# Stores of 128 rows, a last weight chunk in two transfers, and identity matrices made on the chip, in a decoder layer on 8 cores

## The chip, the cores and the metric

The kernel runs on all 8 NeuronCores of one Trainium2 chip. Each core computes 64 of the 512 tokens by itself; nothing is exchanged. The metric is the device time of the slowest core in microseconds, as the median of several runs.

## What is computed

One layer on x of 512 x 1024 in float32:

```python
x = x + 0.5 * swiglu(rms_norm(x, ffn1_norm), w_gate1, w_up1, w_down1)      # d_ff = 2816
z = rms_norm(x, mix_norm) @ w_in                # pool group 512 | q 8x64 | k 2x64 | v 2x64
merged = [rms_norm(causal_pool(u)), rms_norm(sliding_window_attention(q, k, v, sinks))]
x = x + merged @ w_out
x = x + 0.5 * swiglu(rms_norm(x, ffn2_norm), w_gate2, w_up2, w_down2)
x = x + sigmoid(rms_norm(x, ple_norm) @ w_ple_gate) * (p @ w_ple_proj)
```

The attention window is 128 tokens, so each core also needs the 128 tokens ahead of its own 64 (a halo) through the first feed-forward part and the mixer.

## The kernel before

**Weights.** Every core reads all weights once, some 85 MB, in chunks of 128 x 1024 float32 (512 KB) that stand in the order of their use in one array. A ring of slots in SBUF receives them; most loads bring two chunks (1 MB, 8 KB for each of the 128 partitions), the first eight and the last six bring one (4 KB for each partition). SyncE issues all loads from one queue in this order: first x with a small table (two DMAs, L364 and L365), then the loop over `LOADS` at L366, in which `load` (L355) waits until the slot is free (`w_used`, counted up by TensorE) and issues the DMA at L361. Ahead of chunk 34 it issues the constants (L368): mask, start scales, the 128 x 128 identity, the fold matrix (identity plus identity shifted by 64), pool weights and this core's p, for each partition 1152 floats.

**First half.** For the first feed-forward part TensorE multiplies weights as the stationary operand in two float32r parts, which ScalarE (L407, L423) and VectorE (L594) make of each chunk; it starts with 20 warm-up matmuls on `ones` (L836). After chunk `C_MIX` the chunks are used in plain float32, as moving operand, through `tile` (L890).

**Who reads identity and fold.** `ident` and `fold` are slices of `consts` (L165). VectorE rounds mask and identity at L648 and L649, after the first part's last chunk. TensorE uses `ident` in `turn` (L829), its transposes, from the mixer on, and at L1016; `fold` stands in `fold_squares` (L1062).

**GpSimd** sets `ones`, `eps` and `stat` at the start (L379 to L381), later adds three squares (L387) and clears `q_diag` (L389).

**The end.** The gate of the last line of the reference uses the last eight chunks (`C_PLE` on). They stand in two K groups of four chunks. Of each four, the first two serve output columns 0 to 255 of each side, the third columns 256 to 383 and the fourth columns 384 to 511 (`PLE_BANKS`). The 1024 output columns of a token are laid over two sides: partitions 0 to 63 of `x_nat` hold columns 0 to 511 of the core's 64 tokens, partitions 64 to 127 hold columns 512 to 1023. `both` (L892) runs one matmul for each side; each float32 matmul shows as two instructions in the trace. As soon as a piece of `PIECES` (256, 128 and 128 columns) is accumulated, ScalarE takes its sigmoid (L572), VectorE multiplies by the projection of p (L803) and adds x (L804), and SyncE stores it with one DMA for each side (L373), so six stores of 64 rows: 1 KB for each row in the first piece, 512 B in the others. SyncE then waits for all of them (L375).

Of the kernel before, what the change touches and what calls it, by code (L numbers as in the profile page):

```python
# [20 lines left out]
ALU = mybir.AluOpType  # L21
# [3 lines left out]
P = 128  # L25
# [8 lines left out]
OWN = SEQ // CORES  # L34
# [7 lines left out]
COLS = 512  # L42

CHUNK = 1024
# [37 lines left out]
CHUNKS = C_PLE + KD  # L82
# [3 lines left out]
def slot_plan():  # L86

    done = {x: C_DOWN1 + i + 1 for i, x in enumerate(DOWN_ORDER)}
    pair_bytes = 2 * 2 * TOK * 4
    free = [(0, i, 2) for i in range(0, RAW_SLOTS, 2)]  # L90
    for e in range(ACT_SLOTS):
        last_pair = ((e + 1) * CHUNK * 4 - 1) // pair_bytes
        free.append((max(done[half, j] for half in range(2) for j in range(last_pair + 1)), RAW_SLOTS + e, 1))
    free += [(C_MIX, RAW_SLOTS + ACT_SLOTS + e, 1) for e in range(HI_LATE)]
    slot, signal, turn, loads, count = [], [], [], [], [0] * (RAW_SLOTS + ACT_SLOTS + HI_LATE)
    while len(slot) < CHUNKS:
        c = len(slot)
        when, i, n = best = min(free)
        free.remove(best)
        singly = n == 2 and (c < SINGLES or c >= CHUNKS - SINGLES_LATE)  # L100
        for k in range(n if singly else 1):
            count[i + k] += 1
            width = 1 if singly else n
            loads.append((c + k, width, when))
            slot += [i + k + j for j in range(width)]
            signal += [i + k] * width
            turn += [count[i + k]] * width
        free.append((c + n, i, n))
    return slot, signal, turn, loads


SLOT, SIGNAL, SLOT_TURN, LOADS = slot_plan()
# [12 lines left out]
NEAR = max(POOL_WINDOWS)  # L125
K_START = K_MASK + TOK
K_IDENT = K_START + G * NEAR
K_POOL_W = K_IDENT + 2 * P
K_PT = K_POOL_W + G * P
CONSTS = K_PT + 2 * OWN  # L130

# [5 lines left out]
def layer(nc, weights, x_in, consts_in, out):  # L137
    es = ExitStack()
    with es:
# [3 lines left out]
        def sem(name):  # L143
            return es.enter_context(nc.semaphore(name))
# [9 lines left out]
        def region(words):  # L154
            end[0] += words * 4
            return end[0] - words * 4

        def at(name, shape, offset, dt=F32):
            return nc.alloc_sbuf_tensor_at(name, shape, dt, offset=offset)

        consts_at = region(CONSTS)
        consts = at("consts", [P, CONSTS], consts_at)
        mask, mask_r = consts[:, K_MASK:K_START], at("mask_r", [P, TOK], consts_at + 4 * K_MASK, F32R)
        start_scale = consts[:, K_START:K_IDENT].rearrange("p (g q) -> p g q", g=G)
        ident, fold = consts[:, K_IDENT:K_IDENT + P], consts[:, K_IDENT + P:K_POOL_W]  # L165
        pool_w = consts[:, K_POOL_W:K_PT].rearrange("p (g n) -> p g n", g=G)
        pt = consts[:, K_PT:CONSTS].rearrange("p (n q) -> p n q", n=2)
        sums_at = region(TOK)
# [9 lines left out]
        raw, lo = [], []  # L178
# [21 lines left out]
        s = at("s", [P, QP, TOK], h_at + 6144)  # L200
# [26 lines left out]
        x_nat = at("x_nat", [P, COLS], h_at)  # L227
# [18 lines left out]
        row_sq = stat[:, 44:48]  # L246

        raw_loaded = [sem(f"raw_loaded{i}") for i in range(len(ring))]
        x_loaded = [sem(f"x_loaded{i}") for i in range(2)]
        consts_loaded = sem("consts_loaded")  # L250
        memsets, mask_rounded = sem("memsets"), sem("mask_rounded")
        w_hi_act, w_lo_dve, w_used = sem("w_hi_act"), sem("w_lo_dve"), sem("w_used")
        h1_hi, h1_ready = sem("h1_hi"), sem("h1_ready")
        first_hi, last_hi = sem("first_hi"), sem("last_hi")
# [31 lines left out]
        ple_gate, out_ready, out_stored = sem("ple_gate"), sem("out_ready"), sem("out_stored")  # L286
# [13 lines left out]
        def raw_ready(c):  # L300

            return raw_loaded[SIGNAL[c]], 16 * SLOT_TURN[c]
# [25 lines left out]
        def side_rows(side):  # L328
            return slice(side * OWN, (side + 1) * OWN)
# [21 lines left out]
        PIECES = (slice(0, GROUP), slice(GROUP, GROUP + P), slice(GROUP + P, COLS))  # L351

        @block.sync
        def _(sp):
            def load(c, n, when):  # L355

                if when:
                    sp.wait_ge(w_used, when)
                src = weights[c * P * CHUNK:(c + n) * P * CHUNK].rearrange("(p n) -> p n", p=P)
                dst = twice[SLOT[c] // 2][:] if n == 2 else raw[SLOT[c]]  # L360
                sp.dma_start(dst, src).then_inc(raw_loaded[SIGNAL[c]], 16)  # L361

            middle = TABLE_ROOM + HALF * TOK
            sp.dma_start(table_x[:, 0:middle], x_in[:, 0:middle]).then_inc(x_loaded[0], 16)  # L364
            sp.dma_start(table_x[:, middle:], x_in[:, middle:]).then_inc(x_loaded[1], 16)  # L365
            for c, n, when in LOADS:  # L366
                if c == RAW_SLOTS:
                    sp.dma_start(consts[:], consts_in).then_inc(consts_loaded, 16)  # L368
                load(c, n, when)
            for n, cols in enumerate(PIECES):  # L370
                sp.wait_ge(out_ready, n + 1)
                for side in range(2):
                    sp.dma_start(out[:, side * COLS + cols.start:side * COLS + cols.stop],  # L373
                                 x_nat[side_rows(side), cols]).then_inc(out_stored, 16)
            sp.wait_ge(out_stored, 2 * 16 * len(PIECES))  # L375

        @block.gpsimd
        def _(pool):
            pool.memset(ones[:], 1.0).then_inc(memsets, 1)  # L379
            pool.memset(eps[:], EPS).then_inc(memsets, 1)  # L380
            pool.memset(stat[:], 1.0).then_inc(memsets, 1)  # L381

            for d in range(1, HALF):
                pool.wait_ge(x1_squared, d + 1)
                if d >= 2:
                    pool.wait_ge(acc_ready, d - 1)
                pool.tensor_tensor(sq_sum[:], sq_sum[:], x1_sq[:, d % HALF, :], ALU.add).then_inc(acc_ready, 1)  # L387
            pool.wait_ge(w_used, C_MIX)
            pool.memset(q_diag[:], 0.0).then_inc(memsets, 1)  # L389
# [186 lines left out]
        def _(dve):  # L576
# [9 lines left out]
            def lo_to(n):  # L586

                for c in range(split[0], min(n, C_MIX)):
                    if c:
                        dve.wait_ge(w_hi_act, c)  # L590
                    else:
                        dve.wait_ge(first_hi, 1)
                        dve.wait_ge(last_hi, 1)
                    nc.vector.tensor_tensor(lo[SLOT[c]][:], raw[SLOT[c]], f32(hi_slot(c)[:]), ALU.subtract)\  # L594
                        .then_inc(w_lo_dve, 1)
                split[0] = max(split[0], n)
# [48 lines left out]

            lo_to(C_MIX)
            dve.wait_ge(consts_loaded, 16)
            nc.vector.tensor_copy(mask_r[:], mask).then_inc(mask_rounded, 1)  # L648
            nc.vector.tensor_copy(ident_r[:], ident).then_inc(mask_rounded, 1)  # L649
            nc.vector.tensor_scalar(neg_sink, gain(SINK, QP), -1.0, None, ALU.mult).then_inc(neg_ready, 1)  # L650
# [157 lines left out]
        def _(pe):  # L808
# [60 lines left out]
            for n, (half, j) in enumerate(DOWN_ORDER):  # L869
                c = C_DOWN1 + n  # L870
# [21 lines left out]
            def both(dst, x, c, col, n, first, last):  # L892

                for side in range(2):
                    ins = tile(dst[side_rows(side), 0:n], x, c, col + side * n, n, first, last)
                return ins


            def own_tokens(part):
# [30 lines left out]
                if part == 0:  # L930
                    ins.then_inc(proj_done, 1)

            pe.wait_ge(hm_ready, HALF)
            own_tokens(0)
            own_tokens(1)
            for k in range(KD):
                c = (C_KV0, C_KV1)[k // HALF]
# [72 lines left out]
            for pair in range(2):  # L1010
                cols = slice(pair * P, (pair + 1) * P)
                ins = turn(bank[D_BANK][:, cols], d_rows[:, cols])
            ins.then_inc(d_done, 1)
            for j in range(HALF):
                for side in range(2):
                    ins = nc.tensor.matmul(bank[ROW_BANK][side_rows(side), j * P:(j + 1) * P], x_t[:, side * HALF + j, OWNS],  # L1016
                                           ident, start=True, stop=True)
# [15 lines left out]
            for k in range(G):  # L1033
                c = C_WP + k
# [14 lines left out]
            for g in range(2):  # L1049
                for n in range(2):  # L1050
                    c = C_WA + 2 * g + n
# [31 lines left out]
            for u in range(3):  # L1083
# [3 lines left out]
                for i, (j, k) in enumerate(unit_uses(u)):  # L1087
# [5 lines left out]
                    c = unit_first(u) + i  # L1093
# [13 lines left out]
            for g in range(2):  # L1107
                for n in range(NF // 2):
                    c = C_DOWN2 + g * (NF // 2) + n
# [13 lines left out]
            for part, ks in enumerate(K_GROUPS):  # L1123
                pe.wait_ge(h3_ready, part + 1)
                for n in range(4):
                    c = C_PLE + HALF * part + n
                    pe.wait_ge(*raw_ready(c))
                    if n < 2:
                        for j in range(2):
                            k = ks[2 * n + j]  # L1130
                            ins = both(bank[PLE_BANKS[0]], h2_f[:, k, :], c, j * COLS, GROUP, k == 0, k == KD - 1)
                    else:
                        for j, k in enumerate(ks):
                            ins = both(bank[PLE_BANKS[n - 1]], h2_f[:, k, :], c, j * GROUP, P, k == 0, k == KD - 1)
                    ins.then_inc(w_used, 1)
                    if part == 0 and n == 1:
                        turn_x(1, x3_ready, x3_turned)
                    if part == 0 and n == 3:
                        fold_squares(1)
# [116 lines left out]
```

## Time and profile before

| | us |
|---|---|
| median of 3 runs | 271.65 (271.36 to 271.97) |
| profiled execution, own time | 270.69 |
| its span (first to last instruction) by the page | 268.8 |
| spans of cores 0 to 4 | 267.3 to 267.9 |
| spans of cores 5 to 7 | 268.7 to 268.9 |
| TensorE matmul busy | 258.8 |
| VectorE busy | 151.3 |
| ScalarE busy | 127.5 |
| GpSimd busy | 2.9 |

A span counts from the first to the last instruction of a core; the time of an execution adds what lies around it. Views of single cores give core 6 a span of 268.9. In tables with one digit for each slice, a digit is the busy share in tenths. "SPq" is the queue of SyncE, in which DMAs are issued; "PEld" is the weight load of TensorE, which overlaps its matmuls.

### The profile page before, as it was taken

How to read it: one execution, taken by the hardware profiler on the slowest of the kernel's cores; microseconds unless marked ns; L12 is line 12 of the kernel's file. 1: busy time of each engine (PE TensorE's matmuls, PEld its weight loads, DVE VectorE, ACT ScalarE, POOL GpSimd, SP SyncE). 2: the span in 40 equal slices, each digit the busy share in tenths (PEclk: the TensorE clock that was granted, in tenths of full speed). 3: DMA queues.
4: the chain of work that ended last, by engine and by line, in shares of the span. 5: the costliest groups of instructions: out<-in, count | busy, mean ns of one | idle time of the engine just before them, and what ended most of it. 6: DMA issues, size and time to landing. Idle time of an engine off the chain costs nothing.

```text
span 268.8 us, 4531 instructions; the slowest of 8 cores (267.3 to 268.9 us)
## 1 busy us (share of the span) xinstructions
PE 258.8 (96%) x1853; PEld 213.2 (79%) x1853; DVE 151.3 (56%) x253; ACT 127.5 (47%) x226; POOL 2.9 (1%) x11
## 2 busy tenths in 40 slices
PE   8699999999999999999999999999999999999983
PEld 8699999999999999999999995676533336666652
DVE  2698998998888888885555256985300101001003
ACT  4887776876767676784444145453203010300031
POOL 0000000000000000000000020000000000000000
PEclk9999999999999999999999999999999999999999
DMA  6999999999999999999999999999999999999931
GB/s 168 312 318 340 340 349 333 329 338 339 343 335 346 317 321 360 332 345 341 344 327 348 341 332 335 324 341 329 334 343 343 331 347 337 336 332 329 338 137 44
DMA packets 14900, 85.85 MB, mean 319 GB/s; under 512 B 1696, under 2 KB 2080, under 8 KB 6816
## 3 DMA queue, kind: packets, MB, share of 16 engines
q1 hardware_dynamic: 14880, 85.56, 95.1%
q8 instruction: 15, 0.25, 0.4%
q14 instruction: 5, 0.04, 0.0%
HBM read 85.29 MB, written 0.26 MB: 318 GB/s over the span
## 4 chain that ended last, share of the span: by engine, by line
PE 77%; DMA 10%; DVE 9%; ACT 1%; issue 1%; SPq 0%; DVEq 0%
PE bank L822 35%; PE bank L890 22%; PE bank L824 16%; DMA twice<-in_weights 10%; DVE lo L594 3%; PE bank L829 1%; DVE window L669 1%; PE bank L976 1%; PE bank L1002 1%; DVE window L678 1%; ACT hi L407 0%; DVE stat L715 0%; DVE gate_up L620 0%; DVE gate_up L625 0%; PE bank L1021 0%
## 5 line engine op out<-in xcount | busy, mean ns | idle before, releaser
L822 PE MATMUL bank<-h,hi 128*128 128x384 f32 x352 | 98.5, 359 | 2.6 <-ACT hi L423 2.3
L594 DVE TENSOR_TENSOR lo<-twice,hi 128x1024 fp32r<-128x1024 f32 x66 | 80.3, 1223 | 15.9 <-ACT hi L407 15.5
L824 PE MATMUL bank<-h,lo 128*128 128x192 f32 x352 | 85.2, 252 | 0.0
L407 ACT ACTIVATE hi<-twice 128x1024 fp32r<-128x1024 f32 x65 | 68.0, 1052 | 17.3 <-PE bank L824 15.8
L822 PEld LDWEIGHTS bank<-h,hi 128*128 128x128 f32 x352 | 65.7, 188 | 3.3 <-ACT hi L423 2.5
L824 PEld LDWEIGHTS bank<-h,lo 128*128 128x128 f32 x352 | 65.7, 191 | 0.0
L822 PE MATMUL bank<-act,hi 128*128 128x384 f32 x176 | 50.1, 359 | 0.0
L890 PE MATMUL bank<-twice,h_f 128*64 128x512 f32 (+4 forms) x292 | 49.0, 450 | 1.0 <-DMA twice<-in_weights 0.6
L824 PE MATMUL bank<-act,lo 128*128 128x192 f32 x176 | 44.1, 250 | 0.0
L890 PEld LDWEIGHTS bank<-twice,h_f 128*64 128x64 f32 (+1 forms) x292 | 22.4, 140 | 22.2 <-issue 18.3
L824 PEld LDWEIGHTS bank<-act,lo 128*128 128x128 f32 x176 | 33.6, 191 | 0.0
L822 PEld LDWEIGHTS bank<-act,hi 128*128 128x128 f32 x176 | 33.1, 188 | 0.0
L791 DVE SCALAR_TENSOR_TENSOR act_nat<-bank,stat,gate_s 128x512 f32<-128x512 f32 (+1 forms) x3 | 2.1, 707 | 33.7 <-PE bank L890 33.7
L436 ACT ACTIVATE part_lo<-bank 128x384 f32<-128x384 f32 x22 | 10.7, 484 | 12.4 <-PE bank L824 12.4
L890 PE MATMUL bank<-twice,act 128*64 128x256 f32 x128 | 15.1, 381 | 0.0
L620 DVE TENSOR_TENSOR gate_up<-bank,part_lo 128x384 f32<-128x384 f32 x22 | 12.2, 555 | 5.1 <-ACT part_lo L436 4.9
L625 DVE TENSOR_TENSOR gate_up<-gate_up,rstd 128x384 f32<-128x384 f32 x22 | 12.3, 558 | 3.5 <-DVE gate_up L620 0.6
L443 ACT ACTIVATE silu<-gate_up 128x192 f32<-128x192 f32 x22 | 8.0, 364 | 11.1 <-DVE gate_up L625 11.1
L890 PEld LDWEIGHTS bank<-twice,act 128*64 128x64 f32 x128 | 9.0, 137 | 4.9 <-issue 0.7
L890 PE MATMUL bank<-raw,h_f 128*64 128x512 f32 (+2 forms) x60 | 12.3, 509 | 0.0
L560 ACT ACTIVATE gate_s<-bank,stat 128x512 f32<-128x512 f32 (+1 forms) x3 | 2.0, 651 | 21.2 <-PE bank L890 21.2
L532 ACT ACTIVATE x_sq<-x_nat 128x256 f32<-128x256 f32 x4 | 1.7, 417 | 19.3 <-DVE x_nat L754 19.3
(150 smaller groups left out, 178.3 us busy)
## 6 DMA issues: line engine op xcount, KB each, us to landing
twice<-in_weights SPq DMA_DIRECT2D x63, 1024.0 KB, 26.6
raw<-in_weights SPq DMA_DIRECT2D x20, 512.0 KB, 20.0
twice<-in_weights SPq DMA_DIRECT2D x14, 512.0 KB, 14.4
consts<-in_consts SPq DMA_DIRECT2D x1, 576.0 KB, 34.2
table_x<-in_x SPq DMA_DIRECT2D x1, 412.0 KB, 3.3
table_x<-in_x SPq DMA_DIRECT2D x1, 384.0 KB, 5.5
out<-x_nat SPq DMA_DIRECT2D x2, 64.0 KB, 2.2
out<-x_nat SPq DMA_DIRECT2D x4, 32.0 KB, 1.9
```

The lines of the kernel that those rows point to most:

```text
L407: nc.scalar.activation(hi_slot(c)[:], raw[SLOT[c]], ACT.Copy).then_inc(w_hi_act, 1)
L436: nc.scalar.activation(part_lo[:], psum[:, 2 * b:2 * b + 2, TOK:2 * TOK], ACT.Copy).then_inc(gu_copied, 1)
L443: nc.scalar.activation(silu[:], gate_up[:, 0, :], ACT.Silu).then_inc(silu_done, 1)
L594: nc.vector.tensor_tensor(lo[SLOT[c]][:], raw[SLOT[c]], f32(hi_slot(c)[:]), ALU.subtract)\
L620: link(nc.vector.tensor_tensor(gate_up[:], psum[:, 2 * b:2 * b + 2, 0:TOK], part_lo[:], ALU.add))
L625: nc.vector.tensor_tensor(gate_up[:], gate_up[:], rstd1[:].unsqueeze(1).broadcast_to([P, 2, TOK]), ALU.mult).then_inc(gu_scaled, 1)
L669: link(nc.vector.tensor_tensor(window[g][:], last[:, :, length - widths[g]:length], last[:, :, length - widths[g] - back:length - back], A ...
L678: nc.vector.scalar_tensor_tensor(own, own, 1.0 / POOL_WINDOWS[g], near_x[:, :, NEAR:NEAR + OWN], ALU.mult, ALU.subtract).then_inc(window_r ...
L822: ins = nc.tensor.matmul(dst[:, 0:2 * TOK], w[0], x.rearrange("p a t -> p (a t)"), start=first, stop=False)
L824: ins = nc.tensor.matmul(dst[:, 0:TOK], w[1], x[:, 0, :], start=False, stop=last)
L829: return nc.tensor.transpose(dst, src, ident[rows, rows])
L890: return nc.tensor.matmul(dst, x, raw[SLOT[c]][:, col:col + n], start=first, stop=last)
```

## The change

1. Stores: the two DMAs of a piece (one for each side, 64 rows each) become one of 128 rows; the destination is the output array seen as side x token x column.
2. The last chunk of the weights comes in two DMAs of 512 columns each, with a semaphore of its own for the first; TensorE waits for the first half ahead of the chunk and for the second ahead of its third K tile.
3. Identity and fold are no longer among the constants, which shrink from 1152 to 896 floats for each partition. They get a tile `identity` of 256 columns, which GpSimd clears and fills with four selects after the first memsets, each after the one before. VectorE waits for them ahead of L648, TensorE ahead of the mixer.

```diff
-K_POOL_W = K_IDENT + 2 * P
+K_POOL_W = K_IDENT
...
-        ident, fold = consts[:, K_IDENT:K_IDENT + P], consts[:, K_IDENT + P:K_POOL_W]
+        identity = at("identity", [P, 2 * P], region(2 * P))
+        ident, fold = identity[:, 0:P], identity[:, P:2 * P]
...
+                if c == CHUNKS - 1:
+                    row = weights[c * P * CHUNK:(c + 1) * P * CHUNK].rearrange("(p n) -> p n", p=P)
+                    sp.dma_start(raw[SLOT[c]][:, 0:COLS], row[:, 0:COLS]).then_inc(last_half, 16)
+                    sp.dma_start(raw[SLOT[c]][:, COLS:], row[:, COLS:]).then_inc(raw_loaded[SIGNAL[c]], 16)
+                    return
...
-                for side in range(2):
-                    sp.dma_start(out[:, side * COLS + cols.start:side * COLS + cols.stop],
-                                 x_nat[side_rows(side), cols]).then_inc(out_stored, 16)
-            sp.wait_ge(out_stored, 2 * 16 * len(PIECES))
+                sp.dma_start(out.rearrange("q (s n) -> s q n", s=2)[:, :, cols], x_nat[:, cols]).then_inc(out_stored, 16)
+            sp.wait_ge(out_stored, 16 * len(PIECES))
...
+            pool.memset(identity[:], 0.0).then_inc(identity_made, 1)
+            for n, (half, shift) in enumerate(((ident, 0), (fold, 0), (fold, OWN), (fold, -OWN))):
+                pool.wait_ge(identity_made, n + 1)
+                pool.affine_select(half, half, [[-1, P]], ALU.not_equal, 1.0, base=shift, channel_multiplier=1)\
+                    .then_inc(identity_made, 1)
...
             dve.wait_ge(consts_loaded, 16)
+            dve.wait_ge(identity_made, 5)
...
+            pe.wait_ge(identity_made, 5)
             pe.wait_ge(hm_ready, HALF)
...
-                    pe.wait_ge(*raw_ready(c))
+                    pe.wait_ge(*((last_half, 16) if c == CHUNKS - 1 else raw_ready(c)))
...
                         for j, k in enumerate(ks):
+                            if c == CHUNKS - 1 and j == 2:
+                                pe.wait_ge(*raw_ready(c))
```

## Rows read from the trace of the kernel before

**Rows 1.** The page: span, busy times, TensorE and DMA in 40 slices.
```profile
PE 258.8 (96%) x1853; PEld 213.2 (79%) x1853; DVE 151.3 (56%) x253; ACT 127.5 (47%) x226; POOL 2.9 (1%) x11
...
DMA  6999999999999999999999999999999999999931
```
**Rows 2.** Chain of waits of core 6 from 236 us: start, duration, what.
```profile
245.35 17.80 DMA twice<-in_weights
...
263.19 1.12 PE bank L890 x16
...
265.05 0.29 DVE x_nat L804
```
**Rows 3.** The same chain of core 4 from 238 us.
```profile
259.10 3.65 PE bank L890 x48
...
263.49 0.29 DVE x_nat L804
```
**Rows 4.** Spans and clocks of the cores: one of either kind.
```profile
core 0: 267.3 us, clock 0.995
...
core 6: 268.9 us, clock 0.999
```
**Rows 5.** Core 6 by stretches (engines' busy time, clock, DMA, GB/s); DMA queue 260:263.
```profile
10.00:50.00 40.00, 39.49 (x273) 38.83 (x272) 36.28 (x52) 30.43 (x47) 0.00 (x0) 1.00 1.00 337
...
q1 hardware_dynamic: 31, 0.11, 8.7%
```
**Rows 6.** Core 6, timeline from 255 us: start, duration, operation, idle time before it.
```profile
261.95 0.85 PEld L890 LDWEIGHTS bank<-twice,h_f 128*64 128x64 f32 x16 [0.61 <-DMA twice<-in_weights]
...
263.18 0.85 PEld L890 LDWEIGHTS bank<-twice,h_f 128*64 128x64 f32 x16 [0.38 <-DMA twice<-in_weights]
263.26 3.93 SPq L373 DMA_DIRECT2D out<-x_nat  x6
```
**Rows 7.** Line L373, the stores, on cores 6, 0 and 4.
```profile
L373 SPq DMA_DIRECT2D out<-x_nat x6: 542/596/787, 263.3 to 266.6; - x6
DMA to landing us min/median/max: 1.9/1.9/2.3
...
L373 SPq DMA_DIRECT2D out<-x_nat x6: 546/595/596, 261.9 to 265.0; - x6
...
262.44 3.73 SPq L373 DMA_DIRECT2D out<-x_nat  x6
```
**Rows 8.** Timeline and groups of core 6: GpSimd, VectorE and TensorE at the start, later GpSimd.
```profile
0.91 0.15 POOL L381 MEMSET stat<- 128x64 f32 x1
5.40 1.46 DVE L600 SCALAR_TENSOR_TENSOR h<-table_x,h 128x192 fp32r<-128x192 f32 x4 [5.40 <-ACT h L421]
7.13 1.46 DVE L600 SCALAR_TENSOR_TENSOR h<-table_x,h 128x192 fp32r<-128x192 f32 x4 [0.28 <-ACT h L421]
9.66 1.68 PE L822 MATMUL bank<-h,hi 128*128 128x384 f32 x8 [1.59 <-ACT hi L423]
...
L387 POOL TENSOR_TENSOR sq_sum<-sq_sum,x_sq 128x192 f32<-128x192 f32 x3 | 1.8, 603 | 157.1 <-ACT x_sq L457 156.8
L379 POOL MEMSET ones<- 128x128 f32 x1 | 0.2, 206 | 0.3 <-POOLq L1224 0.3
...
150.72 0.22 DVE L649 CAST ident_r<-consts 128x128 fp32r<-128x128 f32 x1
```
**Rows 9.** DMA view of core 0 for 261.5:267.5, 261.5:264.6 (40 slices, then queue) and 264.6:267.5.
```profile
DMA packets 480, 0.26 MB, mean 44 GB/s; under 512 B 96, under 2 KB 480, under 8 KB 480
...
DMA  0000000000000000000048974100369941001563
...
q1 hardware_dynamic: 237, 0.16, 22.0%
...
DMA  0000026720000036620000047510000000000000
...
q1 hardware_dynamic: 243, 0.10, 14.1%
```

More of the change, by code:

```diff
@@ L248, in layer @@
         raw_loaded = [sem(f"raw_loaded{i}") for i in range(len(ring))]
+        last_half = sem("last_half")
         x_loaded = [sem(f"x_loaded{i}") for i in range(2)]
         consts_loaded = sem("consts_loaded")
-        memsets, mask_rounded = sem("memsets"), sem("mask_rounded")
+        memsets, mask_rounded, identity_made = sem("memsets"), sem("mask_rounded"), sem("identity_made")
         w_hi_act, w_lo_dve, w_used = sem("w_hi_act"), sem("w_lo_dve"), sem("w_used")
@@ L1226 @@
     table = small_table(a)
-    eye = np.eye(P, dtype=np.float32)
     shared = {
@@ L1242 @@
             "in_consts": np.concatenate([
-                mask, start_scale, eye, np.roll(eye, OWN, 1) + eye,
+                mask, start_scale,
                 a["pool_w"][0].transpose(1, 0, 2).reshape(P, -1), own_p.reshape(OWN, 2, P).transpose(2, 1, 0).reshape(P, -1)], 1),
```

## The prediction

> **What bounds the kernel now.** I read the page first. TensorE is busy 96% of the span and the DMA engines are at nine tenths or more in nearly all slices, so weights and matmuls run neck and neck [rows 1]. The question is which of the two is late at the end, and it has two answers on one chip. On core 6, the slowest (268.9 us), the chain of waits goes from the last weight load, issued at 245.35 and landed at 263.15, through 16 matmul instructions (263.19), the sigmoid and two VectorE steps, the last at 265.05, to the stores [rows 2]. On core 4 no DMA stands in that chain: TensorE runs through, and its last VectorE step begins at 263.49 [rows 3]. The spans of the cores fall in the same two kinds: cores 5 to 7, which end on the load, are over a microsecond longer than core 0 (267.3 against 268.9 for core 6 [rows 4]), and cores 0 to 4 end on TensorE.
>
> The second thing to see is how the load is late on core 6. In 260 to 263 us only 8.7% of the 16 DMA engines' time is used, 31 packets in 3 us [rows 5]. That is about one engine of 16 (6%) with another now and then: fifteen shares of each weight chunk have landed, and one engine still works through its queue. The last two weight waits of TensorE end at 261.95 and 263.18 [rows 6], so the laggard delivers its share of a chunk (512 KB / 16 = 32 KB) every 1.23 us, 26.6 B/ns. This is the trace's own price for one engine carrying a queue alone.
>
> The third is the tail. The last of three pieces is computed at 265.05 + 0.29 = 265.34, but SyncE is still issuing earlier stores: six issues one after another from 263.26, 3.93 us together [rows 6], the last at 266.6, landing 1.9 us later [rows 7]. The span ends at 268.9.
>
> **The change part by part.** (a) Constants: 2 x 128 columns x 128 rows x 4 B = 131 KB less. They are queued ahead of almost all weights and the queue is never empty (nines [rows 1], and 17.8 us from issue to landing in [rows 2]), so all later weights land earlier. Of the 131 KB each engine has 8.2 KB: 0.31 us at the 26.6 B/ns of the laggard, 0.39 us at the 337 GB/s of the stretch 10 to 50 us [rows 5]. I take 0.35, for cores 5 to 7. On cores 0 to 4 it buys nothing, since TensorE is late there.
>
> (b) Identity and fold on GpSimd: one memset of 256 columns and four selects, one behind the other, after the three memsets, which end at 0.91 + 0.15 = 1.06 us, so warm-up starts as before. The memset lies between one and two of 128 columns (0.21), about 0.3 us; a select has no row and I bound it by 0.2 us (the memset of as many elements) and 0.6 us (the tensor_tensor of 192 columns) [rows 8]. All of it is done between 2.2 and 3.8 us, beside idle VectorE, which starts at 5.40. The first readers are the cast at 150.72 us and TensorE's first transpose some 20 us after it. GpSimd's next own work follows 157 us of idle time [rows 8]. The two waits added (VectorE, TensorE) are long met: an issue slot each, under 0.05 us and not below zero. The cover would have to shrink by over 140 us to matter. Zero.
>
> (c) The last chunk in two DMAs of 2 KB rows. Where the load is late (cores 5 to 7), only 8 of the 16 matmul instructions are left when the last bytes land: weight loads of the 16 stand 0.85 us long [rows 6], so half is 0.43 us saved, less one wait. Against it: eight more packets on the laggard. The cheapest view is that packet time goes by bytes (nothing), the dearest that each packet costs as much as a 4 KB one, 1.23 us / 8 = 0.15 us, which makes the second half land 1.23 us later. A row on packet sizes stands in (d): 1 KB packets take some 62 ns and 512 B ones 27 to 34 ns, close to bytes. So -0.43 us, bounds -0.43 and +0.8. One more issue on SyncE (0.4 us) lies in the 18 us between issue and landing.
>
> (d) The stores, which decide. Six issues become three, so the third is issued when its data is ready instead of 1.25 us later (266.6 against 265.38). That is the gain if a store still runs on all engines. But look at its address pattern. Each of today's stores walks 64 rows on both sides, and each load 128 rows on both. The 96 packets under 512 B of core 0's six stores are completion packets, 16 for each: every store is dealt to 16 engines, four of its 64 rows each [rows 9]. The new destination is (2 sides) x (64 rows) x columns; its outermost dimension has size 2, against 128 partitions in the source. If the shares are cut along the outermost dimension on both sides at once, there are two shares: one engine takes side 0, another side 1, 64 rows each, and the other fourteen get nothing. I hold that for likely because today's equal shares of four rows are such a cut of the outermost dimension, and for patterns of size 2 and 128 no finer cut exists without going down a dimension.
>
> By the Trainium skill (DMA: Bandwidth & Descriptors, "Why a DMA increments its semaphore by 16 and not by 1") that is so: a DMA runs on the largest number of engines up to 16 that divides the slowest dimension other than 1 of both patterns, and its rules for kernel authors warn of an outermost dimension below 16. By that rule these stores run on two engines; the trace agrees where it can (64 and 128 rows, 16 engines), and has no store with a small outermost dimension. The same page speaks for the merge itself: two transfers to disjoint partition halves serialize, and one of 128 partitions is to be used. By that alone the result would be the first rival below.
>
> Price of two shares: all three stores go to the same two queues, 64 KB + 32 KB + 32 KB each. Lower end, the laggard's rate: 131 KB / 26.6 B/ns = 4.9 us. Upper end, the busy time of today's store packets. For core 0 from 264.6 to 267.5 us: 14.1% x 2.9 us x 16 = 6.5 us for 243 packets, 27 ns each, or 34 if the some 50 completion packets among them take none; from 261.5 to 264.6: 22.0% x 3.1 x 16 = 10.9 us, which leaves 62 to 68 ns for a 1 KB packet [rows 9]. Per queue 64 x (68 + 34 + 34) = 8.7 us at most, 64 x (62 + 27 + 27) = 7.4 us at the low reading. Those are bursts of four packets, each with its start-up inside, so a long queue should be quicker; they are writes of small packets, so it should be slower than 4 KB reads. I take 6.2 us, the mean of 4.9 and the low reading of 7.4 (the high one charges the completion packets' time to the data).
>
> Where it lies: on the path from the first store's issue on. Core 6: issue 263.26 - 0.35 = 262.91. Data begins 1.17 us after an issue (core 0: issue at 261.88 [rows 7], first bytes at 263.05, slice 20 of 0.0775 us [rows 9]): 264.08. Plus 6.2 us: 270.3. From the last data to the span's end there are 0.75 us (core 0: last bytes in slice 26 of 0.0725 us, 266.56; span 267.3 [rows 4, 9]): 271.0 us. Against 268.9: +2.1 us. The third piece is computed at 264.6, while the two queues are busy until about 268.8 with the first two, so (c) gives nothing here. Core 4 starts 0.47 us earlier (262.44 [rows 7]) and ends at 270.5.
>
> **Sum.** The profiled execution took 270.69 us around its span of 268.9 [rows 4], and the median of the runs is 271.65. The change is carried over as a difference. Profile: 270.69 + 2.1 = 272.8. Median: 271.65 + 2.1 = 273.8 us, my forecast. With 4.9 us of data it is +0.8 (272.5), with 8.7 +4.6 (276.3).
>
> **The rivals.** First, faster: the stores still run on 16 engines, because shares are cut some other way. Then core 6's third store is issued at 265.38 - 0.35 - 0.43 = 264.6, lands after 1.9 to 2.1 us (four more packets of 0.03 us on each engine), and 0.4 us later the span ends: 267.05, or -1.85 us, 269.8 us by the median. With the dear packets of (c) it is 271.0. For it: nothing in the trace shows fewer than 16 engines in use by a DMA. Against it: no DMA of the trace has an outermost dimension that 16 doesn't divide, so it can't show the other. It decides wherever 128 packets are dealt to more than about four engines. At four, data takes 3.15 us and the end is 264.08 + 3.15 + 0.75 = 268.0, still a gain.
>
> Second: GpSimd's selects are far dearer than bounded and keep VectorE off at the start. VectorE's work on h takes from 5.40 to 8.59 and TensorE's first weight matmul starts at 9.66 [rows 8]; if that work can start only when GpSimd is done, it is late once GpSimd ends after 6.5 us, with selects of over 1.3 us each. At 2 us each GpSimd ends at 9.4, TensorE starts 2.9 us late, and core 4, which has no wait for weights to absorb it, issues its first store at 265.3 and ends at 273.4: 276.2 us by the median.
>
> Third: a middle thing, where the loss of the stores is about what the other parts give back. Two queues would have to carry it all in 6.2 - 2.1 = 4.1 us, above the laggard's rate, or three engines share it (6.2 x 2 / 3 = 4.1).
>
> **Chances.** Two engines 0.83 (own range 272.3 to 276.4: the two ends of the data and 0.2 us for the spread of the runs), 16 engines 0.12, slow selects 0.03, middle 0.02. Something under 0.2% (0.5 us) can't be told from no change here. Faster 0.12, same 0.03, slower 0.85. The range 272.0 to 276.4 leaves the first rival out and little else.
>
> **What would show it.** Completion packets behind the last weights: 6 for three stores if two engines, 48 if 16. The DMA share from 264 us to the end: a flat 0.12 over some 6 us, against three short bursts. Time from issue to landing of the third store: about 6 us against 2. The last chunk on cores 5 to 7: VectorE's last step at about 264.3 us instead of 265.05. Constants: the last weights 0.35 us earlier. GpSimd: done before 4 us. I am wrong if the third store lands 2 us after its issue, and off in size if a 512 B packet in a long queue takes other than some 25 ns.

## The result and the profile after

| | before | changed |
|---|---|---|
| median, us | 271.58 (270.04 to 272.09, 8 runs) | 274.1 (272.84 to 275.38, 8 runs) |
| profiled execution, its own time | 270.69 | 273.11 |
| slowest span in it | 268.9 (core 6) | 271.3 (core 3) |

The ratio is 1.0101 with a 95% interval of 1.0072 to 1.013: the change costs 2.5 us. The forecast was 273.8 us. An execution in which the cores of one die showed a lower granted clock and took tens of microseconds longer is left out of the medians and ranges below.

The spans of the changed kernel, two of eight, answer to [rows 4]:

```profile
core 3: 271.3 us, clock 0.991
...
core 6: 270.4 us, clock 0.989
```

The chain of waits of core 3 from 240 us (start, duration, what) answers to [rows 3]. It has no DMA, and none of the eight cores waited for weights at the end of this execution:

```profile
259.45 3.65 PE bank L901 x48
...
263.85 0.29 DVE x_nat L815
```

The last VectorE step is over at 263.85 + 0.29 = 264.14 us, and the span ends at 271.3: 7.2 us of tail. In the kernel before, core 4, which ended on TensorE as core 3 does here, had 267.9 - (263.49 + 0.29) = 4.1 us [rows 3], and core 6, which ended on the load, 268.9 - 265.34 = 3.6. The waits of SyncE name what it is for (engine, line, for what: total, times, longest):

```profile
SPq L139 <- DMA out<-x_nat: 6.2, 1, 6.2
```

Line L379, the stores, on core 3, and the DMA view of 263.5 to 270.8 us (busy tenths and GB/s in 40 slices of 0.1825 us):

```profile
L379 SPq DMA_DIRECT2D out<-x_nat x3: 527/554/675, 262.8 to 264.2; - x3
```

```profile
DMA  0001010110111101111111111111111111111110
GB/s 0 0 0 34 17 39 34 39 17 34 34 34 34 28 28 45 56 45 45 50 50 45 42 45 42 45 42 45 42 45 42 42 45 42 45 42 45 42 37 0
DMA packets 390, 0.26 MB, mean 36 GB/s; under 512 B 6, under 2 KB 390, under 8 KB 390
...
q1 hardware_dynamic: 390, 0.26, 12.3%
```

This is what to look for. Of 390 packets 384 carry data (3 stores x 128 rows), and six are completion packets, two for each store; the kernel before had 96 for six stores [rows 9]. The DMA share stays at one tenth with no burst: 2 of 16 engines are 12.5%. Data flows from slice 3 (264.05 us) to slice 38 (270.62 us), 6.6 us for 131 KB on each engine. And the third store is issued in time, at 264.2.

GpSimd at the start (start, duration, operation, idle time before):

```profile
0.91 0.15 POOL L386 MEMSET stat<- 128x64 f32 x1
1.00 0.31 POOL L387 MEMSET identity<- 128x256 f32 x1
1.54 1.60 POOL L390 TENSOR_SCALAR_AFFINE_SELECT identity<-identity 128x128 f32<-128x128 f32 x4 [0.23 <-POOL identity L387]
```

**A measure that is steadier than the median.** The time of the slowest of eight cores has a scatter that doesn't come from the stores (last section). The time from the issue of the first store to the end of the span (issue from the timeline, end from the spans) hardly varies from core to core, and it holds the whole tail. "On time" are cores whose TensorE didn't wait for weights at the end, "late weights" those where it did.

| kernel | stores | first store to end, us: on time | late weights |
|---|---|---|---|
| before | 6 x 64 rows, 16 engines | 5.36 to 5.46 | 5.36 to 5.64 |
| changed | 3 x 128 rows, 2 engines | 8.51 to 8.60 | none |
| stores alone | 3 x 128 rows, 2 engines | 8.46 to 8.56 | 8.44 to 8.52 |
| changed, old stores | 6 x 64 rows, 16 engines | 5.32 to 5.42 | 5.48 to 5.49 |
| four engines | 3 x 128 rows | 5.45 to 5.50 | 5.46 to 5.50 |
| eight engines | 3 x 128 rows | 4.16 to 4.23 | 4.40 to 4.50 |
| 16 engines | 3 x 128 rows | 3.28 to 3.36 | 3.66 to 3.75 |
| 16 engines, no split | 3 x 128 rows | 3.29 to 3.46 | 4.00 |
| small packets | 4 x 128 rows, 2 engines | none | 8.40 to 8.47 |
| kernel before, 16 engines | 3 x 128 rows | 3.29 to 3.40 | 3.90 to 4.13 |
| 16 engines, long GpSimd work | 3 x 128 rows | 3.26 to 3.36 | none |
| two queues | 6 x 64 rows, 16 engines | 3.82 to 3.91 | 4.24 to 4.29 |

### The profile page after: what moved, and what is told of

It reads as the page before. It is cut to its first block, busy times and chain, and to the rows that moved or that the text cites. A ratio compares the mean times of both kernels' runs of the same rounds, so it can differ in the third digit from the quotient of the medians.

```text
span 271.3 us, 4539 instructions; the slowest of 8 cores (270.0 to 271.3 us)
## 1 busy us (share of the span) xinstructions
PE 259.1 (95%) x1853; PEld 214.5 (79%) x1853; DVE 151.2 (56%) x253; ACT 127.6 (47%) x226; POOL 4.3 (2%) x16
## 4 chain that ended last, share of the span: by engine, by line
PE 82%; DVE 8%; DMA 4%; ACT 1%; issue 1%; SPq 1%; DVEq 0%
PE bank L833 35%; PE bank L901 28%; PE bank L835 16%; DMA twice<-in_weights 4%; DVE lo L604 2%; PE bank L840 2%; DVE window L680 1%; PE bank L988 1%; PE bank L1014 1%; DVE window L689 1%; ACT hi L417 0%; DVE stat L726 0%; DVE gate_up L630 0%; DVE gate_up L635 0%; PE bank L1033 0%
## 5 line engine op out<-in xcount | busy, mean ns | idle before, releaser
L833 PE MATMUL bank<-h,hi 128*128 128x384 f32 x352 | 98.5, 358 | 2.0 <-DVE lo L604 0.9
L833 PEld LDWEIGHTS bank<-h,hi 128*128 128x128 f32 x352 | 65.6, 188 | 2.9 <-ACT hi L417 0.8
L833 PE MATMUL bank<-act,hi 128*128 128x384 f32 x176 | 50.1, 359 | 0.0
L901 PE MATMUL bank<-twice,h_f 128*64 128x512 f32 (+4 forms) x292 | 48.2, 449 | 0.0
L833 PEld LDWEIGHTS bank<-act,hi 128*128 128x128 f32 x176 | 33.0, 188 | 0.0
L630 DVE TENSOR_TENSOR gate_up<-bank,part_lo 128x384 f32<-128x384 f32 x22 | 12.2, 555 | 5.1 <-ACT part_lo L446 5.1
L635 DVE TENSOR_TENSOR gate_up<-gate_up,rstd 128x384 f32<-128x384 f32 x22 | 12.3, 558 | 3.5 <-DVE gate_up L630 0.6
L901 PE MATMUL bank<-raw,h_f 128*64 128x512 f32 (+2 forms) x60 | 12.3, 509 | 0.0
```

The source lines that it names most:

```text
L630: link(nc.vector.tensor_tensor(gate_up[:], psum[:, 2 * b:2 * b + 2, 0:TOK], part_lo[:], ALU.add))
L635: nc.vector.tensor_tensor(gate_up[:], gate_up[:], rstd1[:].unsqueeze(1).broadcast_to([P, 2, TOK]), ALU.mult).then_inc(gu_scaled, 1)
L833: ins = nc.tensor.matmul(dst[:, 0:2 * TOK], w[0], x.rearrange("p a t -> p (a t)"), start=first, stop=False)
L901: return nc.tensor.matmul(dst, x, raw[SLOT[c]][:, col:col + n], start=first, stop=last)
```

## The experiments

**1. The same three stores on 16 engines.** The theory: the loss comes from the two engines, to which the outermost dimension of 2 confines a store. The rival: stores of 128 rows cost it, or another part does.

```diff
-    out = nc.dram_tensor("out", [OWN, D], F32, kind="ExternalOutput").ap()
+    out = nc.dram_tensor("out", [P, COLS], F32, kind="ExternalOutput").ap()
...
-                sp.dma_start(out.rearrange("q (s n) -> s q n", s=2)[:, :, cols], x_nat[:, cols]).then_inc(out_stored, 16)
+                sp.dma_start(out[:, cols], x_nat[:, cols]).then_inc(out_stored, 16)
```

> The changed kernel with one difference: the output array in DRAM has 128 rows of 512 columns (row = side x 64 + token), so that the destination of a store walks 128 rows like its source; the sides are put next to each other afterwards. If the number of engines is the cause, each store has 16 completion packets, the last one lands some 2.0 us after its issue, and the span ends some 4.7 us earlier than the 271.3 us of the changed kernel (last store issued at 264.2, 2.0 us, 0.4 us: 266.6). Median 268.4 to 269.8 us, against 274.1 for the change. If the loss comes from stores of 128 rows as such, or from the other parts, it stays above 272 us.

Measured: 268.5 us median (268.01 to 270.43), ratio to the kernel before 0.9914 (0.9883 to 0.9946), so 5.6 us less than the change. Line L379 on core 0, and the DMA view of 265 to 268.5 us there:

```profile
L379 SPq DMA_DIRECT2D out<-x_nat x3: 332/343/344, 265.2 to 266.6; - x3
...
DMA to landing us min/median/max: 1.5/1.6/1.7
```

```profile
DMA  0000000000005999613993000001895000000000
...
DMA packets 432, 0.26 MB, mean 75 GB/s; under 512 B 48, under 2 KB 432, under 8 KB 432
```

48 completion packets, 16 for each store, and three short bursts. Same bytes, same rows in a store, same 384 data packets, same issuing order; only the destination's walk differs. It ends at the fast end of what was expected. Two prices came out lower than those of the old stores: an issue takes 0.34 us instead of 0.60, and a store lands in 1.6 us instead of 1.9 [rows 7]. And only two of the seven executions had a core of the slower pace that the last section describes.

**2. The stores alone, and everything but the stores.** First the kernel before with this one edit, then the changed kernel with this edit undone:

```diff
-                for side in range(2):
-                    sp.dma_start(out[:, side * COLS + cols.start:side * COLS + cols.stop],
-                                 x_nat[side_rows(side), cols]).then_inc(out_stored, 16)
+                sp.dma_start(out.rearrange("q (s n) -> s q n", s=2)[:, :, cols], x_nat[:, cols]).then_inc(out_stored, 16)
```

> The kernel before with nothing but the three stores of 128 rows to the destination of sides x tokens. If the stores carry the whole loss: 6 completion packets, some 6.5 us of data at a DMA share of 0.12, median 274.1 to 274.5 us (the change's 274.1 plus up to 0.35 for the constants). If another part takes part in the loss, it is nearer to 272.5 us.

Measured: 274.38 us (273.58 to 276.5), ratio 1.013 (1.0094 to 1.0167); first store to end 8.44 to 8.56 us, as in the changed kernel. The stores carry all of the loss.

> The changed kernel with the six stores of 64 rows of the kernel before: constants, matrices on GpSimd and split last chunk alone. By the prediction cores that end on a weight load gain 0.35 (constants) + 0.43 us (split), others nothing: median 270.8 to 271.6 us against 271.6 before. If one of these parts is itself a loss, it is above 271.9 us.

Measured: 271.91 us (270.43 to 273.56), ratio 1.0021 (0.9997 to 1.0045). It missed the expected 270.8 to 271.6. That isn't a cost at the tail: first store to end is 5.32 to 5.49 us, as in the kernel before but for 0.1 us or so. In the profiled execution the slowest cores (0, 3 and 7, at 270.1, 269.9 and 269.7) are not the ones that end on weights, for which the gain had been worked out (4 and 6, at 268.3 and 268.1). They are some 2.2 us late by 150 us already; see the last section. The gain of two parts that act only on late weights can't be seen behind that. Nor does the record show that one of the parts makes such cores more frequent: 16 of 96 core spans are 269.3 us or more here, and 31 of 184 in the kernel before. In the executions without one (3 of 12, and 7 of 23 before) the medians are 270.4 and 270.5 us.

**3. More engines than two: four and eight.** The destination gets an outermost dimension of 4 or 8 that can't be merged with the next:

```diff
+    out = nc.dram_tensor("out", [4, 33, COLS], F32, kind="ExternalOutput").ap()      # 8 x 17 for eight
...
+                sp.dma_start(out[:, 0:32, cols], x_nat[:, cols]).then_inc(out_stored, 16)
```

> The changed kernel with an output array of 4 blocks of 32 rows (and one unused row between blocks, so that the pattern keeps an outermost dimension of 4). By the cut along the outermost dimension: 12 completion packets, four engines busy (share 0.25), half of the 6.5 us of data, so 3.3 us, and the median 3.2 us below the change: 270.9 us. If the number of engines isn't set by the outermost dimension, it is as with 128 rows (about 269) or as the change (274).

> As with four engines, but 8 blocks of 16 rows (and an unused row between them). By the cut along the outermost dimension: 24 completion packets. Data would take 6.5 x 2 / 8 = 1.6 us in all, less than the 1.4 us between the issues of first and third store plus its own part, so the third store no longer queues behind the first two: the cores at the usual pace end some 0.3 us after those with 16 engines (265.5), at 265.8 to 266.0 us. If fewer engines than 16 cost a fixed price rather than one by bytes for each engine, the span stays near the 267.7 us of four.

DMA view of the kernel with four, core 0, 262.3 to 267.8 us (slices of 0.1375 us), and of the kernel with eight, core 3, 266.5 to 271 (slices of 0.1125 us):

```profile
DMA  0000000001231122222322222222322222000000
...
DMA packets 396, 0.26 MB, mean 48 GB/s; under 512 B 12, under 2 KB 396, under 8 KB 396
```

```profile
DMA  0000000000000024443555423455555410000000
...
DMA packets 408, 0.26 MB, mean 58 GB/s; under 512 B 24, under 2 KB 408, under 8 KB 408
```

12 and 24 completion packets, 4 and 8 for each store: the number of engines is the outermost dimension of the destination where that is 2, 4 or 8, and 16 where it is 128. With four, data flows from slice 9 to slice 34, 3.6 us, near the expected 3.3. First store to end is 8.5, 5.5, 4.2 and 3.3 us for 2, 4, 8 and 16 engines. The step from 2 to 4 saves 3.1 us, about half of the data time of two engines (6.6). With four the kernel is where it was before: median 271.85 us, ratio 1.0008 (0.9981 to 1.0034), against an expected 270.9. With eight, 4.2 us is 0.9 above 16 engines where 0.3 had been expected. Core 3 shows two reasons. The first bytes come 1.3 us after the first issue (266.74 us) instead of 0.8 (experiment 1, core 0: issue at 265.22, bytes from slice 12, 266.05). And data flows from slice 14 to slice 32 without a gap, 2.1 us instead of the expected 1.6, so the third store still queues behind the others. (That kernel and the next ran once each, on another chip, on which the kernel before took 274.89 us; so only the measure of the tail is compared.)

**4. Packet size.** The GB/s line of the changed kernel stays at 17 to 39 for its first 2 us and then rises to 42 to 56. The first store has packets of 1 KB, the others 512 B, so size was a suspect. The first store was cut in two:

```diff
+                for start in range(cols.start, cols.stop, P):
+                    sp.dma_start(out.rearrange("q (s n) -> s q n", s=2)[:, :, start:start + P],
+                                 x_nat[:, start:start + P]).then_inc(out_stored, 16)
```

> The changed kernel with its first store cut into two stores of 128 columns, so that all four stores on the two engines have packets of 512 B. In the changed kernel the first store's 1 KB packets go at 77 ns each at first and 42 to 44 ns later, the 512 B packets at 23.7 ns. If the packet size is at fault for the slow beginning, each of the two engines writes 256 packets in 256 x 23.7 ns = 6.1 us instead of 6.5 and the spans are 0.4 us shorter. If the beginning is slow whatever the packets, the data takes 6.5 us or more and the first packets go at over 30 ns each.

Core 3, 265.5 to 273 us (slices of 0.1875 us):

```profile
DMA  0000111111011111111111111111111111111100
GB/s 0 0 0 14 33 44 35 41 38 22 19 38 44 41 44 44 44 44 44 44 44 44 44 44 44 41 44 44 44 41 44 44 44 44 44 44 44 30 0 0
```

In the steady part 512 B packets go at 44 GB/s, 22 B/ns for each engine, 23 ns each, as in the changed kernel. Data flows from slice 3 to slice 37, 6.6 us as with 1 KB packets. First store to end is 8.40 to 8.47 us, under 0.1 less than the 8.44 to 8.52 of the stores alone on cores with late weights, and not 0.4. Size has a small part at most. The slow beginning of some 2 us is there with both sizes (14 to 44 GB/s here). In the changed kernel it ends long after the last issue does (264.7 us; the rate rises at 266.2). What slows it wasn't isolated.

**5. Old kernel, stores on 16 engines alone; and the split taken out.**

```diff
 first kernel: the kernel before, with
+                sp.dma_start(out[:, cols], x_nat[:, cols]).then_inc(out_stored, 16)
 second kernel: that of experiment 1, without
-                if c == CHUNKS - 1:
-                    row = weights[c * P * CHUNK:(c + 1) * P * CHUNK].rearrange("(p n) -> p n", p=P)
...
-                            if c == CHUNKS - 1 and j == 2:
-                                pe.wait_ge(*raw_ready(c))
```

> The kernel before with nothing but three stores of 128 rows into an output array of 128 rows (16 engines). If the back-to-back issue of six stores was the tail of the kernel before, a core that ends on TensorE ends 2.0 us earlier (last VectorE step to the end: 0.05 + 1.6 to 2.0 + 0.4 us) and one that ends on a load 1.45 us; median 269.3 to 270.0 us. If the other three parts carry some of the gain of the kernel with all four (268.5), the distance between the two is their share: 0.35 us for the split and up to 0.35 for the constants on cores that wait for weights.

Measured: 269.85 us (267.98 to 271.06), ratio 0.9944 (0.9912 to 0.9976). On-time cores 3.29 to 3.40 us from the first store to the end, 2.05 less than before. The median is 1.35 us above that of experiment 1, more than the 0.7 us that the other parts were given. But nine of these ten executions have a core of the slower pace (here a span of 267.5 us or more), against two of seven in experiment 1 and two of five in the next kernel. The one execution without such a core took 267.98 us, and those of the other two kernels 267.85 to 268.83. So no share of the other parts is shown.

> The 16-engine kernel without the split of the last chunk. On cores that wait for the last weights the time from the first store's issue to the last VectorE step goes back from 1.44 to 1.79 us; on the others it stays 1.05. Median 268.5 to 268.9 us. If two packets of 2 KB cost the slow engine more than one of 4 KB, this kernel is faster than the one with the split instead.

Measured: 268.04 us (267.85 to 269.8 in five executions; ratio 0.9887, 0.985 to 0.9923), not to be told apart from the 268.5 with the split. But the timeline of a core with late weights shows the split. Without it (core 4), and then with it (core 6 of the changed kernel with old stores):

```profile
261.80 2.45 SPq L374 DMA_DIRECT2D out<-x_nat  x3
...
263.60 0.29 DVE L810 TENSOR_TENSOR x_nat<-x_nat,open_s 128x128 f32<-128x128 f32 x1
```

```profile
261.32 1.73 PEld L903 LDWEIGHTS bank<-twice,h_f 128*64 128x64 f32 x32 [0.61 <-DMA twice<-in_weights]
...
262.62 3.74 SPq L380 DMA_DIRECT2D out<-x_nat  x6
...
264.06 0.29 DVE L817 TENSOR_TENSOR x_nat<-x_nat,open_s 128x128 f32<-128x128 f32 x1
```

From first store to last VectorE step it is 263.60 - 261.80 = 1.80 us without and 264.06 - 262.62 = 1.44 us with the split. Over all profiles the first kind gives 1.78 to 1.83 us on most cores that end on weights (263.26 to 265.05 before [rows 2, 6]) and the second 1.42 to 1.48. So the split is worth 0.36 us there. And the 2 KB packets cost the slow engine nothing that shows: the 32 weight loads of the last two chunks run through without a wait.

**6. Is GpSimd's work free?** Two prices are asked: whether its length matters, and whether it holds VectorE up.

```diff
-            for n, (half, shift) in enumerate(((ident, 0), (fold, 0), (fold, OWN), (fold, -OWN))):
+            for n, (half, shift) in enumerate(((ident, 0), (fold, 0), (fold, OWN), (fold, -OWN)) * 20):
```

> The 16-engine kernel with the four selects repeated 20 times (80 selects; the matrices stay the same), so that GpSimd works for some 35 us of the first part beside VectorE. If GpSimd's work is covered and doesn't hold VectorE, nothing changes: 268.5 us (up to 269), and VectorE's subtraction stays at 1.22 us. If the two hold each other up, VectorE's instructions grow in the first 35 us and TensorE, which waits for them at the start, is late: over 269.5 us.

Measured: 270.43 us (268.35 to 271.77), ratio 0.9952 (0.9927 to 0.9977), beside 268.04 for the second kernel of experiment 5 on the same chip. Lines of core 0, GpSimd and VectorE's L642, here and then in the kernel of experiment 1:

```profile
17.23 44.97 POOL L390 TENSOR_SCALAR_AFFINE_SELECT identity<-identity 128x128 f32<-128x128 f32 x55 [0.15 <-POOL identity L390]
...
L642 DVE TENSOR_TENSOR act<-act_f,act x6: 439/440/444, 22.2 to 46.4; 128x192 fp32r<-128x192 f32 x6
...
L635 DVE TENSOR_TENSOR gate_up<-gate_up,rstd x7: 557/559/646, 20.4 to 47.5; 128x384 f32<-128x384 f32 x7
```

```profile
L642 DVE TENSOR_TENSOR act<-act_f,act x7: 348/352/359, 22.4 to 49.4; 128x192 fp32r<-128x192 f32 x7
```

They do hold each other up. VectorE's operation on 192 columns takes 440 ns instead of 352, its work on h 510 instead of 417, and its subtraction of 1024 columns up to 1.31 us instead of 1.23. From one select to the next it is 0.82 us (44.97 / 55) beside busy VectorE and 0.40 alone (1.60 / 4 above). The selects themselves last 0.29 us alone and 0.68 in the mean here, single ones up to 1.39, longer than VectorE's subtraction. Core 0 from 15 to 62 us, then core 3 of the changed kernel:

```profile
L390 POOL TENSOR_SCALAR_AFFINE_SELECT identity<-identity 128x128 f32<-128x128 f32 x58 | 39.3, 678 | 8.3 <-POOL identity L390 0.2
```

```profile
L390 POOL TENSOR_SCALAR_AFFINE_SELECT identity<-identity x4: 292/292/293, 1.5 to 2.8; 128x128 f32<-128x128 f32 x4
```

The sum of `bank` and `part_lo` (L630), one of whose inputs lies in PSUM, doesn't grow; here and in experiment 1:

```profile
L630 DVE TENSOR_TENSOR gate_up<-bank,part_lo 128x384 f32<-128x384 f32 x7 | 3.8, 546 | 0.0
```

```profile
L630 DVE TENSOR_TENSOR gate_up<-bank,part_lo 128x384 f32<-128x384 f32 x8 | 4.4, 550 | 0.0
```

The Trainium skill (SBUF — State Buffer, "SBUF: two separate sides") has GpSimd, where its operation reads SBUF, share a pair of ports with VectorE's operations that read two inputs from SBUF, one locking the other out for a whole instruction. The trace agrees in part. The operations that grow have two inputs in SBUF, and single selects are held up for as long as a VectorE instruction. But VectorE's own growth, 0.09 us, is far below the length of a select, and L635, whose two inputs also lie in SBUF, grows in one of seven cases only (646 ns; its median is 559 against 557 in experiment 1).

The median is a poor witness here: nine of ten executions have a core of the slower pace. The cores at the usual pace pass the cast of the identity at 150.5 to 152.0 us here and at 149.9 to 150.6 in the second kernel of experiment 5. The one execution without a slower core took 268.35 us, and the three of the second kernel of experiment 5 took 267.85 to 268.04. So some 0.3 to 0.5 us of the 2.4 between the medians can be followed. The slower pace is more frequent here (19 of 80 core spans, against 3 of 40 there and 14 of 80 in the first kernel of experiment 5); whether GpSimd's work has a part in that isn't shown.

In the change the selects end at 3.14 us and VectorE begins at about 5 us, so nothing of it is paid.

**7. The old output layout on two issue queues.**

```diff
-                for side in range(2): ...
+                sp.dma_start(out[:, cols], x_nat[side_rows(0), cols]).then_inc(out_stored, 16)
...
+                act.wait_ge(out_ready, n + 1)
+                act.dma_start(out[:, COLS + cols.start:COLS + cols.stop], x_nat[side_rows(1), cols]).then_inc(out_stored, 16)
```

> The changed kernel in the output layout of the kernel before: stores of 64 rows on 16 engines, side 0 issued by SyncE and side 1 by ScalarE, so that three issues stand on each queue. If the issue queue was the tail, the last store is issued within 0.1 us of its data and lands 1.9 to 2.1 us later: median 268.9 to 269.7 us. ScalarE's three issues stand behind its last sigmoid. If issues of two engines wait for each other, it is nearer to the kernel before, 271 us.

Measured: 270.3 us (268.06 to 271.31), ratio 0.9941 (0.9908 to 0.9974), beside a kernel before of 271.86: a gain of 1.6 us, less than expected in the median. Seven of the ten executions have a core of the slower pace; the three without take 268.06 to 268.88 us. Core 0:

```profile
261.86 1.84 SPq L379 DMA_DIRECT2D out<-x_nat  x3
...
262.20 1.82 ACTq L586 DMA_DIRECT2D out<-x_nat  x3
262.92 0.29 DVE L818 TENSOR_TENSOR x_nat<-x_nat,open_s 128x128 f32<-128x128 f32 x1
```

ScalarE begins its issues 0.34 us behind SyncE and both end 0.5 and 0.8 us after the last VectorE step (263.21); the tail is 3.82 to 3.91 us, 1.5 less than before. Without a change of the array's layout this is the best found; with it, experiment 1 is.

## Why the prediction was right, point by point

- **Stores on two engines (chance 0.83).** Shown by the completion packets (2 for each store), the flat share of 12.3%, and by four settings of the outermost dimension. The rule of the Trainium skill (DMA: Bandwidth & Descriptors, "Why a DMA increments its semaphore by 16 and not by 1") holds in all of them: 6, 12, 24 and 48 completion packets for three stores.
- **Their price.** Predicted were 1.17 + 6.2 + 0.75 = 8.1 us from the first issue to the end. Measured: 8.51 to 8.60. The term that was too small is the data: 6.6 us, 20 B/ns for each engine, between the ends of 4.9 and 7.4 us. The mean of the two ends was near, but it isn't the mechanism: in the steady part an engine makes 22 B/ns, and a slow beginning costs the rest.
- **Where it starts.** Predicted: core 6, first issue at 262.91, since its weights are late. In the profiled execution no core had late weights, and the slowest one (core 3) issued at 262.79. That this came out alike is luck: which cores have late weights changes from one execution to the next (cores 5 to 7 before, none after, four in experiment 1). Nor did cores 0 to 4 all run through before: core 3 waited 0.24 us for weights. From span to span the change costs 271.3 - 268.9 = 2.4 us where 2.1 was forecast: the tail is 0.4 longer than predicted, and the slowest core began it 0.1 earlier.
- **Issues in time.** The last issue begins 1.4 us after the first (262.8 to 264.2) instead of 3.1 (261.9 to 265.0 on core 0 [rows 7]). This gain of 1.7 us is real once the stores have 16 engines. There the tail is 2.05 us shorter (experiment 5), as it also is some 0.4 shorter from the last issue to the end (experiment 1, core 0: 266.6 to 268.5, against 265.0 to 267.3).
- **Constants (0.35 us on cores with late weights).** Not shown. The two kernels of experiment 5 differ in nothing but the constants and where the matrices come from, but the slower pace hides a difference of this size between them, and lateness itself varies by more than 0.35 us between executions.
- **Split (0.43 us, bounds -0.43 and +0.8).** 0.36 us at no cost of packets. In the change it is worth nothing, as predicted, as the third store waits for two busy engines.
- **GpSimd (zero; selects of 0.2 to 0.6 us, done by 2.2 to 3.8).** 0.40 us each, done at 3.14. The second rival's mechanism, which had a chance of 0.03, does exist, but with a size of 0.09 us on a VectorE operation (a quarter at 192 columns, 7% at 1024) rather than a full stop, and the selects end before VectorE begins.
- **First rival, 16 engines: 269.8 us.** Run by itself it gives 268.5. The step that missed is the landing of a store, 1.6 us instead of 1.9 to 2.1: on a core with late weights it is 3.7 us from the first issue to the end, and the rival had 267.05 - 262.91 = 4.1. The rest of the 1.3 us isn't in the tail; few executions of that kernel had a core of the slower pace.
- **The break-even point.** "At four, still a gain" was wrong. The step that failed is the data time at four engines, half of 6.2 us: with it the prediction has 1.17 + 3.15 + 0.75 = 5.1 us from first store to end. Measured are 5.5, with data of 3.6 us, and the kernel before has the same. The rest of that gain was the constants' 0.35, which no run shows.

## What to carry to other kernels

Before merging DMAs, look at the outermost dimension of both address patterns of the merged one, not only at its count of rows: these stores had 128 rows, but were dealt out by a dimension of 2, and the completion packets in the trace tell how many engines a DMA had. A small transfer at the end of a kernel has nothing that hides it, so there the number of engines and the number of issues in a row both count in full; a destination laid out like the source gives both (3.3 us of tail against 5.4). And an edit that helps only cores that wait for weights can't be seen in the time of the slowest core when another cause makes a core slower by more.

## What wasn't expected of the hardware

**Two paces of TensorE at the full granted clock.** In many executions some cores run the first part's matmuls 1.7% slower, at the same granted clock (1.00, the higher of the two levels, 2.4 GHz) and with no wait. L833 in the window 100 to 150 us of experiment 1, core 0 and then core 3:

```profile
L833 PE MATMUL bank<-act,hi x126: 361/364/367, 113.6 to 149.8; 128*128 128x384 f32 x126
```

```profile
L833 PE MATMUL bank<-act,hi x138: 358/358/361, 110.9 to 149.8; 128*128 128x384 f32 x138
```

The same window by engine (busy time and count of PE, PEld, DVE, ACT and POOL, then clock, DMA share and GB/s), core 0 and then core 3. TensorE is busy throughout on both and does fewer matmuls on core 0:

```profile
100.00:150.00 50.00, 50.00 (x347) 50.00 (x346) 33.22 (x39) 29.41 (x36) 0.00 (x0) 1.00 1.00 342
```

```profile
100.00:150.00 50.00, 50.00 (x353) 50.00 (x352) 33.63 (x40) 28.39 (x34) 0.00 (x0) 1.00 1.00 340
```

Core 0 starts its matmuls of the second kind at 113.6 us, core 3 at 110.9. The slow ones (cores 0, 2, 5, 7 there) reach the cast of the identity at 152.65 to 153.34 us, the others at 149.94 to 150.89, about 2.5 us apart in the mean. Which cores it is changes from execution to execution: none in the profiled ones of the kernel before and the changed one, three with the old stores, one with four engines. As the metric is the slowest of eight, one such core decides a run, which fits cores at 272.5 to 273.5 us in some executions of the changed kernel; there is no trace of those. The cause is open.

**What an issue costs depends on the pattern.** It is mostly 0.55 to 0.60 us for 64 rows out of half the partitions, 0.50 to 0.68 (0.59 to 0.76 with eight engines) for 128 rows to sides x tokens, and mostly 0.34 for 128 rows whose destination walks like the source, single ones up to 0.70. In the kernel with small packets one of the four issues took 1.4 to 1.5 us on every core.
